# Attention's divide, its logs and the scaling of a later weight moved; first values and first MLP data loaded early

## The diff under test

- The sum of accumulator and PSUM is written as four operations of 64 rows each: numerators of both heads into one tile of 128 rows, denominators into another. Log, exponential and product then each run once on 128 rows; the product writes its result in order and reads its inputs with a stride.
- ScalarE's logs of a tile unit are issued two groups later than before, and ahead of the exponential of that step.
- GpSimd scales two pieces of retention's output weights in each pair, after the stores of tiles 1 and 4, where it scaled all eight ahead of the first store; SyncE loads two pieces in each pair.
- Of the first pair's values, those for dilations 16 and 1 are loaded by SyncE within the projection's last tile, ahead of that tile's last store. Buffers are placed in memory so that they lie over data that is finished with by then.
- The first MLP's first up weights, residual tile, output weights and activations are loaded within attention. GpSimd no longer waits at the end of attention for its stores; the activation loads wait for the stores that they need.
- In both MLPs one group of the down projection stands before the norm's matmuls where it stood after them; the load of the second residual tile comes after the first tile's output projection.

The diff, without the new buffer placement of the MLP and what only passes arguments on:

```diff
@@ -392,14 +396,18 @@
             e.wait_ge(a.ct, 3 * n + 3)
             e.dma_start(out=a.W["abT"][512 + i * 128:640 + i * 128, t * NT:(t + 1) * NT],
                         in_=a.ost[n % 3][:]).then_inc(a.o_st[n % 3], 16)
+            if (t, i) == (NTILES - 1, 2):
+
+                for s in range(3):
+                    e.wait_ge(a.v_st[s], 16 * ((4 * NTILES - s + 2) // 3))
+                for slot, dil in ((0, 16), (1, 1)):
+                    e.wait_ge(a.xn, 8 * (NTILES - 1 + slot))
+                    attn_load_values(b, e, 0, slot, dil)
         elif kind == "v":
             n, r0 = a.n[s], t * NT + i * 128
             e.wait_ge(a.vc, 2 * n + 2)
             e.dma_start(out=a.W["v0p"][r0:r0 + 128, :],
                         in_=a.vst[n % 3][:].rearrange("p h e -> p (h e)")).then_inc(a.v_st[n % 3], 16)
-    for s in range(3):
-        e.wait_ge(a.o_st[s], 16 * ((4 * NTILES - s + 2) // 3))
-        e.wait_ge(a.v_st[s], 16 * ((4 * NTILES - s + 2) // 3))
...
@@ -480,13 +488,19 @@
     b.q, b.kk = mixer_state(k)
     b.W = W
     b.acc = k.buf([128, 2, 16, S // 16], F32)
-    b.vb = k.bufs(3, [128, 32, 256], BF16)
+
+    last = k.buf([128, 32, 256], BF16)
+    assert k.cur == X_AT
+    b.vb = k.bufs(2, [128, 32, 256], BF16) + [last]
     b.pt = k.bufs(NPT, [128, 2, NT], BF16)
-    b.sum = k.bufs(2, [128, 2, NT], F32)
-    b.rc = k.bufs(2, [128, NT], F32)
+    assert k.cur == X_AT + 45056
+    b.num = k.bufs(2, [128, NT], F32)
+    b.den = k.bufs(2, [128, NT], F32)
     b.out = k.bufs(2, [128, NT], BF16)
+    assert k.cur == MIX_AT
     b.wsf = k.bufs(2, [128, 16, 128], F32)
     b.wsb = k.bufs(2, [128, 16, 128], BF16)
+    assert k.cur == UP_AT
     b.units = [u for c in range(4) for u in attn_units(c)]
     b.groups = [(u, j) for u, unit in enumerate(b.units) for j in range(len(unit[3]))]
     b.gi = {x: i for i, x in enumerate(b.groups)}
@@ -509,7 +523,18 @@
...
 
+def attn_added(b):
+
+    out, n = [], 0
+    for u in b.units:
+        n += 1 if u[0] == "wide" else 4
+        out.append(n)
+    return out
+
+
 def attn_pe(k, b, e):
+    ac_at = attn_added(b)
+
     def scores(i):
         u, j = b.groups[i]
         _, c, _, groups = b.units[u]
@@ -536,7 +561,7 @@
         e.wait_ge(b.ex, i + 1)
         e.wait_ge(b.v_ld[slot], count)
         if j == 0 and u >= 2:
-            e.wait_ge(b.ac, u - 1)
+            e.wait_ge(b.ac, ac_at[u - 2])
         for s, (kb, _, place) in enumerate(subs):
             for hh in range(2):
                 mm = e.matmul(attn_place(k.ps[4 + 2 * (u % 2) + hh], dil, place),
@@ -556,17 +581,17 @@
 def attn_act(k, b, e):
     def logs(u):
         n = b.tn[u]
-        sm, rc = b.sum[n % 2], b.rc[n % 2]
-        e.wait_ge(b.ac, u + 1)
-        if n >= 2:
-            e.wait_ge(b.dv, 2 * (n - 1))
-        e.activation(out=rc[0:64, :], in_=sm[64:128, 0, :], func=AF.Ln).then_inc(b.lg, 1)
-        e.activation(out=rc[64:128, :], in_=sm[0:64, 1, :], func=AF.Ln).then_inc(b.lg, 1)
-        e.wait_ge(b.lg, 3 * n + 2)
-        e.activation(out=rc[:], in_=rc[:], func=AF.Exp, scale=-1.0).then_inc(b.lg, 1)
-
-    late = {b.end[u] + AHEAD + 1: u for u in b.tiles}
-    for i in range(len(b.groups) + AHEAD + 2):
+        den = b.den[n % 2]
+        e.wait_ge(b.ac, ac_at[u])
+        e.activation(out=den[:], in_=den[:], func=AF.Ln).then_inc(b.lg, 1)
+        e.wait_ge(b.lg, 2 * n + 1)
+        e.activation(out=den[:], in_=den[:], func=AF.Exp, scale=-1.0).then_inc(b.lg, 1)
+
+    ac_at = attn_added(b)
+    late = {b.end[u] + AHEAD + 3: u for u in b.tiles}
+    for i in range(len(b.groups) + AHEAD + 4):
+        if i in late:
+            logs(late[i])
         if i < len(b.groups):
             u, j = b.groups[i]
             w = 128 * len(b.units[u][3][j][2])
@@ -575,71 +600,84 @@
                 e.wait_ge(b.pv, i - NPT + 1)
             e.activation(out=b.pt[i % NPT][:, :, 0:w], in_=k.psum[:, 2 * (i % 2):2 * (i % 2) + 2, 0:w],
                          func=AF.Exp, scale=0.125).then_inc(b.ex, 1)
-        if i in late:
-            logs(late[i])
 
 
 def attn_dve(k, b, e):
     def divide(u):
         n = b.tn[u]
-        sm, rc, out = b.sum[n % 2], b.rc[n % 2], b.out[n % 2]
-        e.wait_ge(b.lg, 3 * n + 3)
+        num, den, out = b.num[n % 2], b.den[n % 2], b.out[n % 2]
+        e.wait_ge(b.lg, 2 * n + 2)
         if n >= 2:
             e.wait_ge(b.o_st[n % 2], 16 * (n // 2))
-        for hh in range(2):
-            rows = slice(64 * hh, 64 * hh + 64)
-            e.tensor_tensor(out=out[rows, :].rearrange("p (m r) -> p r m", r=16),
-                            in0=sm[rows, hh, :].rearrange("p (r m) -> p r m", r=16),
-                            in1=rc[rows, :].rearrange("p (r m) -> p r m", r=16), op=ALU.mult).then_inc(b.dv, 1)
-
+        e.tensor_tensor(out=out[:].rearrange("p (m r) -> p m r", r=16), in0=num[:].rearrange("p (r m) -> p m r", r=16),
+                        in1=den[:].rearrange("p (r m) -> p m r", r=16), op=ALU.mult).then_inc(b.dv, 1)
+
+    ac_at = attn_added(b)
     for u, (kind, c, at, groups) in enumerate(b.units):
         banks = k.psum[:, 4 + 2 * (u % 2):6 + 2 * (u % 2), :]
         e.wait_ge(b.pv, b.end[u] + 1)
         if kind == "wide":
             h, q4 = at
             if u and b.units[u - 1][0] == "tile":
-                e.wait_ge(b.ac, u)
+                e.wait_ge(b.ac, ac_at[u - 1])
             e.tensor_copy(out=b.acc[:, :, 4 * q4:4 * q4 + 4, 128 * h:128 * h + 128],
                           in_=banks.rearrange("p a (r m) -> p a r m", r=4)).then_inc(b.ac, 1)
         else:
             n = b.tn[u]
             if at == 0:
-                e.wait_ge(b.ac, u)
+                e.wait_ge(b.ac, ac_at[u - 1])
             if n >= 2:
-                e.wait_ge(b.dv, 2 * (n - 1))
-            e.tensor_tensor(out=b.sum[n % 2][:].rearrange("p a (r m) -> p a r m", r=16),
-                            in0=b.acc[:, :, :, 32 * at:32 * at + 32],
-                            in1=banks.rearrange("p a (r m) -> p a r m", r=16), op=ALU.add).then_inc(b.ac, 1)
+                e.wait_ge(b.dv, n - 1)
+
+            for hh in range(2):
+                for low in range(2):
+                    src = slice(64, 128) if low else slice(0, 64)
+                    dst = b.num if hh == low else b.den
+                    rows = slice(64 * hh, 64 * hh + 64)
+                    e.tensor_tensor(out=dst[n % 2][rows, :].rearrange("p (r m) -> p r m", r=16),
+                                    in0=b.acc[src, hh, :, 32 * at:32 * at + 32],
+                                    in1=banks[src, hh, :].rearrange("p (r m) -> p r m", r=16),
+                                    op=ALU.add).then_inc(b.ac, 1)
         if u and b.units[u - 1][0] == "tile":
             divide(u - 1)
     divide(len(b.units) - 1)
 
 
 def attn_pool(k, b, e):
-    for oc in range(8):
-        s = oc % 2
-        e.wait_ge(b.w_ld[s], 16 * (oc // 2 + 1))
-        if oc >= 2:
-            e.wait_ge(b.w_st[s], 16 * (oc // 2))
-        e.tensor_tensor(out=b.wsb[s][:], in0=b.wsf[s][:],
-                        in1=k.gng.rearrange("p (a o) -> p a o", o=1).broadcast_to([128, 16, 128]),
-                        op=ALU.mult).then_inc(b.ws, 1)
-        e.wait_ge(b.ws, oc + 1)
-        e.dma_start(out=b.W["r_wo"][oc], in_=b.wsb[s][:]).then_inc(b.w_st[s], 16)
-    for u in b.tiles:
-        n, (_, c, t, _) = b.tn[u], b.units[u]
-        e.wait_ge(b.dv, 2 * n + 2)
+
+    for n, u in enumerate(b.tiles):
+        _, c, t, _ = b.units[u]
+        e.wait_ge(b.dv, n + 1)
         e.dma_start(out=b.W["abT"][c * 128:(c + 1) * 128, t * NT:(t + 1) * NT],
                     in_=b.out[n % 2][:]).then_inc(b.o_st[n % 2], 16)
+        if t in (1, 4):
+            oc = 2 * c + (t == 4)
+            s = oc % 2
+            e.wait_ge(b.w_ld[s], 16 * (c + 1))
+            if c:
+                e.wait_ge(b.w_st[s], 16 * c)
+            e.tensor_tensor(out=b.wsb[s][:], in0=b.wsf[s][:],
+                            in1=k.gng.rearrange("p (a o) -> p a o", o=1).broadcast_to([128, 16, 128]),
+                            op=ALU.mult).then_inc(b.ws, 1)
+            e.wait_ge(b.ws, oc + 1)
+            e.dma_start(out=b.W["r_wo"][oc], in_=b.wsb[s][:]).then_inc(b.w_st[s], 16)
     for s in range(2):
-        e.wait_ge(b.o_st[s], 16 * len(b.tiles) // 2)
         e.wait_ge(b.w_st[s], 16 * 4)
 
 
-def attn_sp(k, b, e):
-    v0 = b.W["v0p"]
+def attn_load_values(b, e, c, slot, dil):
+    v0, ec, nb = b.W["v0p"], slice(c * 256, (c + 1) * 256), 32 // dil
+    for r in range(dil):
+        for k0 in range(0, nb, 8):
+            nk = min(nb, 8)
+            src = v0[r + dil * 128 * k0:r + dil * (128 * (k0 + nk) - 1) + 1:dil, ec]
+            e.dma_start(out=b.vb[slot][:, nb * r + k0:nb * r + k0 + nk, :],
+                        in_=src.rearrange("(kb j) e -> j kb e", j=128)).then_inc(b.v_ld[slot], 16)
+
+
+def attn_sp(k, a, b, e):
+
     for c in range(4):
-        ec = slice(c * 256, (c + 1) * 256)
         free = [None, None, None]
         if c:
```

(87 more changed lines are left out.)

## The computation

```python
# x: (8, 4096, 1024) float32
def dilated_attention(q, k, v):          # DILATED = ((128, 1), (512, 4), (2048, 16)), 8 heads x 64
    for window, dil in DILATED:
        split = lambda t: t.reshape(Bn, H, L, dil, hd).swapaxes(2, 3)
        o, lse = banded_causal_attention(split(q), split(k), split(v), window // dil)
        ...
    wts = jax.nn.softmax(jnp.stack(lses), axis=0)
    return jnp.sum(wts[..., None] * jnp.stack(outs), axis=0)

def even_mixer(xn, w_in, q_gain, k_gain, sconv_w, w_out):
    q, k, v, gate_b, gate_c, h = split(xn @ w_in)
    q, k = rms_norm(heads(q), q_gain), rms_norm(heads(k), k_gain)
    a = dilated_attention(q, k, v)
    b = gate_b * causal_dwconv(gate_c * h, sconv_w)
    return jnp.concatenate([a, b], axis=-1) @ w_out

def conv_glu_ffn(xn, w_up, conv_w, w_down):          # D_FF = 2816
    g, val = jnp.split(causal_dwconv(xn @ w_up, conv_w), 2, axis=-1)
    return (jax.nn.silu(g) * val) @ w_down

# layer 0: x = x + even_mixer(norm(x));     x = x + conv_glu_ffn(norm(x))
# layer 1: x = x + retention_mixer(norm(x)); x = x + conv_glu_ffn(norm(x))
```

## Baseline

| what | value |
|---|---|
| time, median of 3 | 4115.06 us (4114.54 to 4120.8) |
| the profiled execution | 4114.69 us, span of its slowest core 4113.1 us |
| TensorE busy, matmuls | 3758.6 us, 91% of the span |
| VectorE busy | 2596.6 us, 63% |
| ScalarE busy | 2140.9 us, 52% |
| GpSimd busy | 255.6 us, 6% |
| mean granted TensorE clock | 0.966 |

### Profiler output for the unedited kernel

The page is one execution under the profiler, slowest core; times in us unless marked ns, Lnnn a source line. Parts: engine busy times, 40 slices in busy tenths (PEclk is TensorE's granted clock), DMA queues, the critical chain, the costliest instruction groups (busy, mean ns, idle before and its releaser), DMA issues.

```text
span 4113.1 us, 67832 instructions; the slowest of 8 cores (4074.5 to 4113.1 us)
## 1 busy us (share of the span) xinstructions
PE 3758.6 (91%) x19654; PEld 1723.7 (42%) x19654; DVE 2596.6 (63%) x3806; ACT 2140.9 (52%) x4122; POOL 255.6 (6%) x481
## 2 busy tenths in 40 slices
PE   7999667589999999997999999999995999999999
PEld 3434344333444444443444444444442444444444
DVE  3444377576665666673666667666663877677774
ACT  4655466465554555552444444444442766566663
POOL 1000300000000000000011101111110000000000
PEclk9999888899999999998999999999997999999999
DMA  6696634255557764545656666666643454555544
GB/s 134 142 157 108 192 95 118 81 167 180 185 178 225 198 214 155 196 167 183 214 188 210 194 198 210 228 200 202 196 151 120 165 192 164 177 200 193 193 163 159
DMA packets 276335, 719.03 MB, mean 175 GB/s; under 512 B 22096, under 2 KB 83792, under 8 KB 264912
## 3 DMA queue, kind: packets, MB, share of 16 engines
q1 hardware_dynamic: 253600, 600.10, 44.2%
q0 software_dynamic: 22384, 114.60, 12.5%
HBM read 699.18 MB, written 120.59 MB: 199 GB/s over the span
## 4 chain that ended last, share of the span: by engine, by line
PE 78%; DMA 9%; ACT 4%; issue 4%; DVE 4%; SPq 1%; POOL 0%; DVEq 0%; ACTq 0%; POOLq 0%
PE ps L805 26%; PE ps L785 14%; PE ps L1125 11%; PE ps L1135 6%; PE ps L1116 5%; PE ps L243 5%; DMA abT<-sb 3%; PE ps L774 3%; DMA sb<-ffn_dn_b 2%; PE ps L1172 1%; PE ps L1162 1%; PE ps L522 1%; PE ps L542 1%; DVE sb L591 1%; ACT sb L576 1%
## 5 line engine op out<-in xcount | busy, mean ns | idle before, releaser
L805 PE MATMUL ps<-sb,sb 128*128 128x512 bf16 x5632 | 1258.6, 382 | 26.0 <-DVE sb L882 15.0
L895 DVE SCALAR_TENSOR_TENSOR sb<-sb,sb,sb 128x512 f32<-128x512 f32 x1408 | 986.2, 747 | 442.0 <-ACT sb L849 429.7
L805 PEld LDWEIGHTS ps<-sb,sb 128*128 128x128 bf16 x5632 | 552.6, 98 | 707.9 <-issue 54.1
L848 ACT ACTIVATE sb<-ps 128x512 f32<-128x512 f32 x704 | 420.0, 597 | 790.4 <-PE ps L805 789.9
L785 PE MATMUL ps<-sb,sb 128*128 128x512 bf16 x2816 | 635.6, 383 | 18.5 <-DMA sb<-ffn_dn_b 17.9
L849 ACT ACTIVATE sb<-ps,sb 128x512 f32<-128x512 f32 x704 | 482.9, 686 | 0.0
L1125 PE MATMUL ps<-sb,sb 128*128 128x512 bf16 x2048 | 482.8, 379 | 0.0
L785 PEld LDWEIGHTS ps<-sb,sb 128*128 128x128 bf16 x2816 | 277.1, 99 | 359.7 <-issue 35.0
L243 PE MATMUL ps<-sb,sb 128*128 128x512 bf16 x1280 | 303.1, 389 | 21.8 <-DVE sb L351 16.0
L1231 ACT ACTIVATE sb<-sb 128x512 bf16<-128x512 f32 x254 | 159.1, 628 | 248.9 <-DVE sb L1317 248.4
L875 DVE TENSOR_TENSOR sb<-ps,sb 128x512 f32<-128x512 f32 x192 | 131.2, 689 | 235.9 <-PE ps L785 198.6
(11 more groups left out here) (111 smaller groups left out, 3544.5 us busy)
## 6 DMA issues: line engine op xcount, KB each, us to landing
sb<-ffn_up_b SPq DMA_DIRECT2D x352, 512.0 KB, 4.4
sb<-ffn_dn_b SPq DMA_DIRECT2D x128, 704.0 KB, 6.1
sb<-r_wvg_b SPq DMA_DIRECT2D x64, 1024.0 KB, 9.1
sb<-rope SPq DMA_DIRECT2D x64, 512.0 KB, 6.8
sb<-r_wqk_b SPq DMA_DIRECT2D x128, 256.0 KB, 5.2
sb<-r_wo SPq DMA_DIRECT2D x128, 256.0 KB, 3.7
ffn_up_b<-ffn_up_f POOLq DMA_DIRECT2D x44, 512.0 KB, 11.3
sb<-xT SPq DMA_DIRECT2D x32, 512.0 KB, 12.5
```

The source lines that it names most:

```text
L805: mm = e.matmul(pp[:], f.wub[n % 3][:, kc, half * 128:half * 128 + 128], f.xnb[t % 2][:, kc, :], start=kc == 0, stop=kc == 7)
L848: e.activation(out=ub[:, half, 2:NT + 2], in_=pp[:], func=AF.Copy).then_inc(f.au, 1)
L895: e.scalar_tensor_tensor(out=y[:, half, :], in0=ub[:, half, tap:tap + NT], scalar=k.ffn_cw[:, f.layer, ch, tap:tap + 1], in1=y[:, half, :] ...
```

## Expected

The prediction took attention and its edges to be bound by hand-overs between engines, not by one full engine. Its terms, 28 + 20 + 8 + 2 + 29 + 14 = 101 us, took 4115 to 4014 us, range 3990 to 4042.

## Timing with the edit

Run time went down by 2.9%.

The kernel after takes 3997.28 us (median of four; three of them took 3993.77 to 3998.87) against 4114.8 us before: ratio 0.9709, 95% interval 0.9689 to 0.9728, or about 118 us less. The prediction was 4014 us, with 3990 to 4042 us as its range. In some runs, most of those of the experiments among them, the cores of one half ran slower, so whole times are those of the other runs, and the time inside a stage is read from one execution, as the median of its cores or on cores at their usual pace.

A forecast was written before the change was run, and what follows sets the result against it.

The forecast's parts named there:

- The hold behind the eight scalings: Attention's first pair: VectorE's third divide waits for a buffer behind GpSimd's eight scalings; spreading them over the pairs saves 28 us.
- the step: Attention's forecast: removing the wait behind GpSimd's scalings, quicker units and shorter pair changes, added as 28 + 20 + 8 us.
- The units' pace: Attention units of dilations 1 and 4: three activations between exponentials become two, later; 20 of 30 us come back.
- the stress on later logs: Attention units: the two remaining activations come later, with their input ready; part of the 20 us expected back.
- The pair changes: Between attention's pairs, TensorE waits 22 us for VectorE's copies; one divide of at most 2.4 us saves 8.
- The early values: Attention's start: values are there, but last store and barrier stand behind twenty loads; 2 us instead of the 11.7 us wait.
- The first output projection: After attention: weights, activations and residual in place, stores not waited for; 27 us of 36.4, plus 2 before the first up-projection.
- The down group ahead of the norm's matmuls: MLP: a down group before the norm covers most of the norm's matmuls' 17.2 us wait for squares; 14 us.
- The other side: SyncE's early issues delay the barrier, VectorE's adds set the pace, first MLP tile stalls; near 4125 us; chance of slower 0.01.

## Afterwards

### Why the prediction was right, and where its sizes were off

- The main cause is attention: it is 80.4 us shorter, of 118 for the whole. From its first to its last value matmul 327.8 us passed before and 247.4 after, and with its three parts alone (scalings spread, full rows, later logs), and no early load, 251.3 us. The prediction had 56 us for it.
- The hold behind the eight scalings was put at 28 us, from TensorE's one wait of 28.4 us. In the first pair the trace shows 33.7 us: 29.2 in the held unit, 1.2 in the two behind it and 3.3 in the one ahead, whose two divides took 8.56 us for 4.7 beside the scalings. In the wait TensorE ran no matmul, its granted clock was 0.59 on average, and the first pair of matmuls behind it took 1.01 us for 0.59. But the step took the parts as independent. With the scaling spread alone attention took 314 us, 14 us less: on half rows each scaling holds up a divide (5.12 us for 2.3), in a unit in which VectorE had 0.6 us to spare. The 33.7 us are there in full only because the same change shortened VectorE's work and moved the logs.
- The units' pace was put at 20 us, from ScalarE's three activations between exponentials; it was 23.8 us (6.5 to 5.75 us a unit). Size and mechanism were right, and so was the stress on later logs. With late logs and half rows, three activations still, a unit took 6.53 us as before, and TensorE waited 1.08 us in it for an exponential; with full rows and early logs it took 6.99 and the wait was 1.54, since ScalarE stood 1.15 us for the four adds; with both, 5.75 and 0.3. VectorE's half-row work, 5.95 us where it ran without a pause, would have been the next limit.
- The pair changes were put at 8 us; they gave 22.1 (TensorE's own wait there fell from 22.0 to 5.3), the largest term that was mis-sized. The divide was bounded by the 2.4 us of a half-row one. It took 1.16 us, so that VectorE reaches the next pair's copies with almost nothing left to do: 23.1 us from one pair's last add to the next one's first, for 30.5. With the spread and full rows, logs as before, it was already 24.
- The early values were put at 2 us. From the last projection matmul to the first value matmul it is 3.5 us less, but no run shows that this is theirs: the two other kernels with early values took 22.1 and 22.7 us there, those without 21.3 to 23.8. What the prediction expected to happen did: twenty loads in SyncE's queue, with the last store and the barrier behind them. TensorE waits 16.6 us at the barrier in place of 7.1 us there and 11.7 us for values.
- The first output projection was put at 27 us and 2 more; it was 23.9 and 1.1. With the loads put back to their stage the two stretches were 20.0 and 30.0 us instead of 10.1 and 22.2, so 18 us are the loads and 7 the shorter end of attention and the stores that GpSimd no longer waits for.
- The down group ahead of the norm's matmuls was put at 14 us; in the first MLP it was 21.6. The wait for squares fell by 12.0 us (15.0 to 3.0, medians of the cores), near what was expected. The rest is 6 us less of waits for loads and 5 us less of busy time, less 3 us more of waits for VectorE. Only part of it is the group's: with it put back the first MLP took 901.2 us for 877.0, but kernels whose first MLP is as before took 893.6 to 898.6, and the one with the group in front and its first data loaded late 880.6, so the group is worth some 13 to 24 us. The second MLP, which has the same group moved, gained 3.
- The forecast terms add up to 101 us, the measured ones to 134, and yet the whole came out 118 us lower. The projection, which the change barely touches, ended 5 us later on the middle core, and the slowest core of the profiled run was among the latest there (429.3 us) and took 889.8 us in the first MLP, 13 more than the middle one.
- The other side, in which SyncE's issues and four adds eat the gains, did not come: the adds are 1.5 us more in a unit, the divide 3.5 us less, and VectorE is idle 1.7 us in each unit.

### What to carry to other kernels

Two changes can be worth little apart and much together: here full rows, with fewer activations but longer adds ahead of them, made the unit longer (6.99 us), later logs alone left it as it was (6.53), and both together gave 5.75. Work out what the slowest engine waits for in the loop as it would be, before parts of a change are summed or dropped. A time that matches a theory doesn't show its cause: look at who waits in the trace. When work is moved on GpSimd, look at which VectorE instructions it will run beside, not only at what it delays in its own queue. Ahead of a barrier, count what stands behind new loads in the queue that issues them.

### What the runs showed of the hardware

- A VectorE product of two tiles in SBUF stood still while GpSimd multiplied two operands from SBUF: 5.12 us for 2.3, ending 2.2 us after GpSimd's end; and 8.56 us for a pair of 4.7 beside two such instructions in the kernel before. Adds with one input in PSUM beside the same GpSimd instruction kept their time (2.83 us for four).
- The half-row divide read its inputs in order and wrote its 2-byte results at a stride of 16 elements: 2.33 us for 64 x 512. Reading at a stride of 32 elements and writing in order, the full-row one took 1.16 us for 128 x 512. Twice the rows can't make it shorter, so the halving is put down to the order of access; no run changed that alone.
- Short waits of TensorE, six of 2.1 us and as many under 0.5 in a stretch of 880 us that is otherwise dense, came with 3 to 9 us more of its busy time (852 us without them, 856 to 861 with them, at a granted clock of 0.984 and 0.974 to 0.979).
